# Low-rank gate products as one matmul each of 48 rows, narrow token tiles with both weight parts side by side, the second turn of o one unit up, a table load moved up

### Which function is being tuned?

```python
u = _rmsnorm(h, mix_pre_g[i])
proj = u @ w_in[i]
(nq, nkc, nvc, nks, nvs, nkw, nvw, ngate,
 gq, gk, gv, gdown, gog) = jnp.split(proj, split_points, axis=-1)
...
g_pre = (gdown @ gla_gate_up[i] + gla_gate_bias[i]).astype(jnp.float32)   # (1024 x 16) @ (16 x 256)
g_log = (jax.nn.log_sigmoid(g_pre) / GLA_GATE_NORM).reshape(B, S, GLA_HEADS, GLA_KEY_DIM)
...
mix = jnp.concatenate([o_nsa, o_gla], axis=-1) @ w_out[i]
h = h + _rmsnorm(mix, mix_post_g[i])

f = _swiglu(_rmsnorm(h, ffn2_pre_g[i]), ffn2_w_gate[i], ffn2_w_up[i], ffn2_w_down[i])
h = h + 0.5 * _rmsnorm(f, ffn2_post_g[i])
e = p[i] @ ple_proj[i]
gate = jax.nn.sigmoid(h @ ple_gate[i])
h = h + _rmsnorm(e * gate, ple_post_g[i])
```

### What does the change do?

The weight parts of slots 0 and 1, of slots 2 to 4 and of slot 5 now lie in one tensor each, so that a view can take the high and the low part of a unit together. For token tiles 0 to 2 each chunk of 128 input features takes two matmuls in place of three: the high part of u by both weight parts (288 columns), and the low part of u by the high weights (144 columns), added into the first 144; VectorE then scales both halves and adds them. `gdown` and `gla_gate_up` are split on VectorE into parts stacked to 48 rows (high, low, high of `gdown` against high, high, low of `gla_gate_up`), and each gate product is one float32r matmul over 48 rows; the first two stand later in tile `gv` 1. `gla_gate_up` is loaded three times, by GpSimd's queue. The second turn of o stands one unit earlier, and the load of Sqrt's table stands before the rounding of the last two units ahead of the norm.

```diff
@@ -185,6 +185,8 @@
         return "dve"
     if name in ("q", "gq", "gog"):
         return "act"
+    if name == "tok" and i < WT0:
+        return "dve"
     return "act" if v % 2 == 0 else "dve"
 
 
@@ -290,14 +292,13 @@
 
 
     ring_a = Region(ops_at, ops_end)
-    wa_hi = ring_a.take("wa_hi", [P, 2, UNIT], F32R)
-    wa_lo = ring_a.take("wa_lo", [P, 2, UNIT], F32R)
+    wa = ring_a.take("wa", [P, 4, UNIT], F32R)
     ring_b = Region(sums_at, ops_at)
     assert RING * HALF * 4 == 7 * 2048
-    wb = [ring_b.take(n, [P, UNIT], F32R) for n in ("wb_hi2", "wb_hi3", "wb_lo2", "wb_hi4", "wb_lo4", "wb_lo3")]
-    gup = ring_b.take("gup", [RANK, PAIRS * P])
+    wb = ring_b.take("wb", [P, 6, UNIT], F32R)
+    gup = ring_b.take("gup", [3 * RANK, PAIRS * P], F32R)
     keep = ring_b.take("keep", [P, SCAN])
-    wb += [ring_b.take(n, [P, UNIT], F32R) for n in ("wb_hi5", "wb_lo5")]
+    wb5 = ring_b.take("wb5", [P, 2, UNIT], F32R)
 
     x_at = ring_a.at
@@ -344,7 +345,7 @@
     qT = over_f.take("qT", [P, HEADS * P])
     gq = over_f.take("gq", [P, PAIRS, P])
     gd_at = over_f.at
-    gdT = over_f.take("gdT", [RANK, SEQ])
+    gdT = over_f.take("gdT", [3 * RANK, SEQ], F32R)
 
     q_tok = place("q_tok", [P, (HEADS + PAIRS) * P], F32, gd_at)
+
+    gd_parts = place("gd_parts", [P, NT, 3, RANK], F32R, over_x.at)
+    gup_raw = place("gup_raw", [3 * RANK, PAIRS * P], F32, over_x.at + size([P, NT, 3, RANK], F32R))
     gb = over_x.take("gb", [P, PAIRS, SEQ])
 
@@ -485,11 +491,14 @@
             sp.wait_ge(lo_ready, rounded(raw_before(u)))
         sp.dma_start(raw(u), A["weights"][u]).then_inc(raw_loaded[raw_slot(u)], 16)
 
+    def both_of(u):
+
+        i = u % SLOTS
+        hi, lo = [(0, 2), (1, 3), (0, 2), (1, 5), (3, 4), (0, 1)][i]
+        return (wa if i < 2 else wb if i < 5 else wb5)[:, hi:lo + 1:lo - hi, :]
+
     def slot_of(u):
-
-        i = u % SLOTS
-        hi, lo = {2: (0, 2), 3: (1, 5), 4: (3, 4), 5: (6, 7)}.get(i, (0, 0))
-        return (wa_hi[:, i, :], wa_lo[:, i, :]) if i < 2 else (wb[hi][:, :], wb[lo][:, :])
+        return both_of(u)[:, 0, :], both_of(u)[:, 1, :]
 
     def act_round(act, u, free=None):
@@ -1131,6 +1140,12 @@
             dst, src, scale = gv[:, i, :], PS[:, bank, :], own_rstd(i)
         else:
             dst, src, scale = gog[:, :], PS[:, bank, :], own_rstd(NT - 1)
+        if name == "tok" and i < WT0:
+            n = c1 - c0
+            eng.tensor_scalar(dst, src, scale, None, ALU.mult).then_inc(narrow_kept, 1)
+            eng.wait_ge(narrow_kept, i + 1)
+            eng.scalar_tensor_tensor(dst, PS[:, bank, n:2 * n], scale, dst, ALU.mult, ALU.add).then_inc(v_dve, 1)
+            return
         if engine == "act":
             eng.activation(dst, src, ACT.Silu if name == "gog" else ACT.Copy, scale=scale).then_inc(v_act, 1)
         else:
@@ -1356,9 +1371,10 @@
                     b = t - (LAST - 4)
                     act.wait_ge(*used(U_FFN2))
                     act.activation(e_sb[:, b * HALF:(b + 1) * HALF], PS[:, 6 + b, :], ACT.Copy).then_inc(e_kept, 1)
+            if u == U_GATE + SLOTS - 4:
+                act.activation(tok_stat[:, 1, PLE_NORM + 1:PLE_NORM + 2], eps[:, 0:1], ACT.Sqrt)
             act_round(act, u, used(u - SLOTS + 1))
 
-        act.activation(tok_stat[:, 1, PLE_NORM + 1:PLE_NORM + 2], eps[:, 0:1], ACT.Sqrt)
         bank_squares(FFN2_NORM, 2, used(U_GATE))
         tok_sqrt(FFN2_NORM, (tok_joined, 2), doubled=True)
@@ -1736,7 +1752,7 @@
 
         for i, k in enumerate(OUT_ORDER):
             u = U_OUT + i
-            if i == 4:
+            if i == 3:
 
                 turn_set(1, o_tok, (o_scaled, 2 * HEADS + 1))
+
+            pool.wait_ge(v_ready, V_AT["h", 1] + 1)
+            for i in range(3):
+                pool.dma_start(gup_raw[i * RANK:(i + 1) * RANK, :], A["gla_gate_up"]).then_inc(gup_loaded, 16)
             pool_late(pool)
 
@@ -2155,16 +2174,40 @@
 
             gx_, gb_ = [x[:, :, :].rearrange("p a b -> p (a b)") for x in (gx, gb)]
             by_chunk = [x[:, :, :].rearrange("p a (n c) -> p a n c", c=CHUNK) for x in (gx, gb)]
+
+            def split_gate_inputs():
+
+                for e, k in ((v_act, "act"), (v_dve, "dve")):
+                    tiles = [w for w in range(len(V_TILES)) if V_TILES[w][0] == "tok" and tile_owner(w) == k]
+                    dve.wait_ge(e, owner_rank(tiles[-1]))
+                dve.wait_ge(v_ready, V_AT["h", 1] + 1)
+                gd = tokv[:, :, TOK_AT["gdown"]:TOK_AT["gdown"] + RANK]
+                dve.tensor_copy(gd_parts[:, :, 0, :], gd).then_inc(gd_split, 1)
+                dve.tensor_copy(gd_parts[:, :, 2, :], gd)
+                dve.wait_ge(gd_split, 1)
+                dve.tensor_tensor(gd_parts[:, :, 1, :], gd, gd_parts[:, :, 0, :].bitcast(F32), ALU.subtract).then_inc(gd_split, 1)
+
+            def split_gate_weights():
+                dve.wait_ge(gup_loaded, 48)
+                dve.tensor_copy(gup[:, :], gup_raw[:, :]).then_inc(gup_split, 1)
+                dve.wait_ge(gup_split, 1)
+                low = slice(2 * RANK, 3 * RANK)
+                dve.tensor_tensor(gup[low, :], gup_raw[low, :], gup[low, :].bitcast(F32), ALU.subtract).then_inc(gup_split, 1)
+
             for v in range(len(BOTH), len(V_TILES)):
                 if tile_owner(v) == "bias":
                     bias_tile(dve, v)
                 empty_tile(dve, "dve", v)
+                if V_TILES[v] == ("tok", NT - 1):
+                    split_gate_inputs()
                 for u in ROUND_AT.get(v, ()):
                     dve_rest(dve, u)
+                if V_TILES[v] == ("tok", NT - 1):
+                    split_gate_weights()
                 if V_TILES[v] == ("gv", 0):
                     for h in range(2):
                         dve.wait_ge(gd_turned, h + 1)
-                        dve.tensor_copy(gdT[:, h * HALF:(h + 1) * HALF], PS[0:RANK, GD_BANKS[h], :]).then_inc(gd_kept, 1)
+                        dve.tensor_copy(gdT[:, h * HALF:(h + 1) * HALF], PS[0:3 * RANK, GD_BANKS[h], :]).then_inc(gd_kept, 1)
                 if V_TILES[v] == ("gv", 1):
                     for j in range(4):
                         pair, h = divmod(j, 2)
-            GATE_INPUTS_AT = {("gv", 1, 2): 0, ("gv", 1, 4): 1, ("gv", 1, 6): 2, ("gv", 2, 1): 3}
+            GATE_INPUTS_AT = {("gv", 1, 4): 0, ("gv", 1, 5): 1, ("gv", 1, 6): 2, ("gv", 2, 1): 3}
 
             def token_tile(dst, name, t, c0, c1, width, chunks=2):
@@ -2311,6 +2354,20 @@
                         mm = pe_.matmul(dst, a, b, start=(k == 0 and s == 0), stop=(k == KC - 1 and s == 2))
                 return mm
 
+            def narrow_tile(bank, t, c0, c1):
+
+                n = c1 - c0
+                for k in range(KC):
+                    unit, kk = UNIT_OF["tok" + str(k // 2)], k % 2
+                    if kk == 0:
+                        pe_.wait_ge(lo_ready, rounded(unit))
+                    x = [y[:, k, t * P:(t + 1) * P] for y in (u_hi, u_lo)]
+                    w = both_of(unit)[:, :, kk * TOKW + c0:kk * TOKW + c1]
+                    pe_.matmul(PS[:, bank, 0:2 * n].rearrange("p (a n) -> p a n", a=2), x[0], w, start=(k == 0), stop=False,
+                               skip_group_check=True)
+                    mm = pe_.matmul(PS[:, bank, 0:n], x[1], w[:, 0, :], start=False, stop=(k == KC - 1), skip_group_check=True)
+                return mm
+
             def compress(x):
 
                 n, i = divmod(x, NW1)
@@ -2330,7 +2387,7 @@
                 pair, h = divmod(j, 2)
                 if j == 0:
                     pe_.wait_ge(gd_kept, 2)
-                    pe_.wait_ge(small_loaded, 64)
+                    pe_.wait_ge(gup_split, 2)
                 if j == 3:
                     pe_.wait_ge(gx_ready, 1)
@@ -2369,7 +2426,10 @@
                         mm = pe_.transpose(PS[:, V_BANKS[v], c * P:(c + 1) * P], xT[:, 4 * i + c, OWN:SEQ], ident[:, :])
                 elif name == "tok":
                     c0, c1 = tok_cols(i)
-                    mm = token_tile(PS[:, V_BANKS[v], 0:c1 - c0], name, i, c0, c1, TOKW)
+                    if i < WT0:
+                        mm = narrow_tile(V_BANKS[v], i, c0, c1)
+                    else:
+                        mm = token_tile(PS[:, V_BANKS[v], 0:c1 - c0], name, i, c0, c1, TOKW)
                 else:
                     mm = token_tile(PS[:, V_BANKS[v], :], name, i if name == "gv" else NT - 1, 0, HALF, HALF)
                 mm.then_inc(v_ready, 1)
@@ -2386,9 +2446,10 @@
                 if (name, i) == ("gv", 0):
                     for w in (V_AT["tok", NT - 2], V_AT["tok", NT - 1]):
                         pe_.wait_ge(*bank_emptied(w))
+                    pe_.wait_ge(gd_split, 2)
                     for t in range(NT):
-                        mm = pe_.transpose(PS[0:RANK, GD_BANKS[t // 4], (t % 4) * P:(t % 4 + 1) * P],
-                                           tokv[:, t, TOK_AT["gdown"]:TOK_AT["gdown"] + RANK], ident[:, :])
```

(7 more changed lines are left out.)

### Where does the old version spend its time?

The page is one execution under the profiler, slowest core; times in us unless marked ns, Lnnn a source line. Parts: engine busy times, 40 slices in busy tenths (PEclk is TensorE's granted clock), DMA queues, the critical chain, the costliest instruction groups (busy, mean ns, idle before and its releaser), DMA issues.

```text
span 1055.6 us, 13071 instructions; the slowest of 8 cores (1052.1 to 1055.6 us)
## 1 busy us (share of the span) xinstructions
PE 1036.7 (98%) x4946; PEld 852.0 (81%) x4946; DVE 732.2 (69%) x1109; ACT 427.3 (40%) x684; POOL 3.6 (0%) x18
## 2 busy tenths in 40 slices
PE   8999999999999999999999999999999999989996
PEld 6878888888888888888888888877897776978885
DVE  6796766768576766767586666889622645699995
ACT  7663223231322223132322323543322455488885
POOL 1000000000000000000000000000000000000000
PEclk9999999999999999999999999999999999999998
DMA  8112112121121112121211113601563224699991
GB/s 261 41 40 80 44 56 61 41 73 31 57 61 46 54 54 67 41 61 41 60 60 40 61 40 97 202 1 41 168 187 90 60 81 163 187 299 334 328 341 48
DMA packets 32574, 108.13 MB, mean 102 GB/s; under 512 B 3688, under 2 KB 4480, under 8 KB 32256
## 3 DMA queue, kind: packets, MB, share of 16 engines
q1 hardware_dynamic: 32368, 107.25, 32.4%
q10 hardware_dynamic: 144, 0.05, 0.0%
HBM read 106.76 MB, written 0.52 MB: 102 GB/s over the span
## 4 chain that ended last, share of the span: by engine, by line
PE 90%; DVE 5%; ACT 2%; DMA 1%; issue 1%; SPq 0%; DVEq 0%; ACTq 0%
PE PS L847 36%; PE PS L869 22%; PE PS L1662 8%; PE PS L2311 7%; PE PS L2282 2%; PE PS L2260 2%; PE PS L817 2%; PE PS L2324 1%; PE PS L1806 1%; PE PS L1643 1%; PE PS L1607 1%; DMA x_first<-in_xt 1%; DVE wb_lo L504 1%; PE PS L666 1%; PE PS L1630 1%
## 5 line engine op out<-in xcount | busy, mean ns | idle before, releaser
L847 PE MATMUL PS<-x_op,r_hi 128*128 128x512 f32 x1120 | 344.8, 389 | 0.0
L847 PEld LDWEIGHTS PS<-x_op,r_hi 128*128 128x128 f32 x1120 | 210.3, 188 | 43.6
L847 PE MATMUL PS<-x_op,r_lo 128*128 128x512 f32 x560 | 217.8, 389 | 0.0
L869 PE MATMUL PS<-h_hi,r_hi 128*128 128x512 f32 x352 | 137.7, 391 | 0.8 <-ACT fT L957 0.5
L869 PE MATMUL PS<-h_hi,r_lo 128*128 128x512 f32 x352 | 137.0, 389 | 0.0
L869 PE MATMUL PS<-h_lo,r_hi 128*128 128x512 f32 x352 | 137.0, 389 | 0.0
L975 DVE TENSOR_TENSOR fT<-fT,PS 128x512 f32<-128x512 f32 x160 | 105.8, 682 | 36.3 <-PE PS L869 36.3
L847 PEld LDWEIGHTS PS<-x_op,r_lo 128*128 128x128 f32 x560 | 105.1, 188 | 21.8
L545 ACT ACTIVATE r_hi<-w_raw 128x512 fp32r<-128x512 f32 x108 | 66.8, 623 | 101.6 <-PE PS L869 87.5
L545 ACT ACTIVATE r_hi<-s_raw 128x512 fp32r<-128x512 f32 x80 | 49.2, 626 | 91.3 <-PE PS L869 33.6
L869 PEld LDWEIGHTS PS<-h_hi,r_hi 128*128 128x128 f32 x352 | 66.1, 188 | 15.7 <-ACT fT L957 0.9
(11 more groups left out here) (341 smaller groups left out, 1668.9 us busy)
## 6 DMA issues: line engine op xcount, KB each, us to landing
w_raw<-in_weights SPq DMA_DIRECT2D x112, 512.0 KB, 3.7
w_more<-in_weights SPq DMA_DIRECT2D x60, 512.0 KB, 10.9
xT<-in_xt SPq DMA_DIRECT2D x2, 2048.0 KB, 14.2
w<-in_cmp_w SPq DMA_DIRECT2D x16, 256.0 KB, 4.1
x_first<-in_xt SPq DMA_DIRECT2D x7, 512.0 KB, 10.9
early_gains<-in_early_gains SPq DMA_DIRECT2D x1, 1536.0 KB, 15.4
late_gains<-in_late_gains SPq DMA_DIRECT2D x1, 1024.0 KB, 11.0
w_raw<-in_weights SPq DMA_DIRECT2D x4, 128.0 KB, 5.8
```

Of the source, the lines that this page charges most:

```text
L847: mm = pe_.matmul(PS[:, bank, :], a, b, start=(OPENS[i] and j == 0 and s == 0), stop=(j == PAIRED - 1 and s == 2), skip_group_check=True)
L869: mm = pe_.matmul(PS[:, ring[r % 4], :], a, b, start=(c == 0 and s == 0), stop=(c == 1 and s == 2))
```

### How fast was the old version?

| | |
|---|---|
| median of 3 runs | 1057.81 us (1057.01 to 1058.52) |
| the profiled execution's own time | 1057.3 us |
| its span, slowest core (of 8: 1052.1 to 1055.6) | 1055.6 us |
| TensorE busy | 1036.7 us, 98% |
| VectorE busy | 732.2 us, 69% |
| ScalarE busy | 427.3 us, 40% |
| TensorE on the chain that ended last | 90% |
| VectorE, ScalarE, DMA on that chain | 5%, 2%, 1% |
| HBM traffic of the core | 106.76 MB read |

### What was expected?

TensorE was taken to bound the kernel nearly everywhere (98% busy, 90% of the chain of waits). The terms 1.7 + 4.0 - 0.3 + 0.7 + 0.1 = 6.2 us gave about 1051.6 us; predicted 1051.7, range 1049.5 to 1054.3 us.

### Did it help?

Change in run time: -0.44%.

The changed kernel takes 1053.17 us (median of 10 runs), the kernel before 1057.67 us in the same comparison. The ratio is 0.9956, with a 95% interval of 0.9945 to 0.9967: 4.7 us less (0.44% of 1057.67), between 3.5 and 5.8. The forecast was 1051.7 us in a range of 1049.5 to 1054.3. Two of the ten runs of the changed kernel, in which one die ran at a lower clock, are left out of the ratio.

The account below looks back on a forecast made before the run.

Parts of the forecast that it names:

- The gate products: Four gate products: each falls from about 1.25 us of TensorE's stream to about 0.23 us as one float32r matmul; saves 4.0 us.
- The narrow tiles: Token tiles 0 to 2: 0.75 us saved in tiles 1 and 2 each, 0.2 us in tile 0; together 1.7 us.
- VectorE's splits: Ahead of the rounding of a gv unit and the turned gdown's copy, both nearly late: 0.3 us given back.
- The turn of o: One unit earlier it hides a wait of 1.41 us; half counted, 0.7 us, because of the second FFN's weight stream.
- the feared wait: Near the second FFN's end, ScalarE's rounding waits for a load, with h2's split behind it; only 0.7 us of the turn counted.
- The table load: It leaves the norm's path, but VectorE's last rounding moves behind it: 0.1 us saved.

### Why was the prediction right in direction and size, and which terms were off?

The forecast was 6.2 us less than 1057.8 in a range of 1049.5 to 1054.3 us. Measured were 1053.17 us, which lies in the range, and 4.7 us less than the kernel before (3.5 to 5.8), an interval that doesn't reach the 6.2.

**The main cause.** About half of the gain, 2.55 us, comes from the four gate products. One took two passes of plain float32, about 1.25 us of TensorE's stream; as one float32r matmul over 48 rows it takes 0.62. The stretch of TensorE's stream that holds all four fell from 39.9 to 37.35 us (medians over the cores), and with the products alone put back it rose to 39.95 us, while that kernel, on another chip, stood only 0.16% below the kernel before (0.01 to 0.32%). Second is o's turn, 1.35 us, third the narrow tiles, about 1.1 us. That TensorE's stream sets the time is in line with this: on the slowest core VectorE got 2.6 us more to do, and the time fell.

**The gate products (predicted 4.0 us, measured 2.55): the step that failed.** The prediction said that a product of 512 columns takes "about the 0.23 us of its neighbours". It took 0.62 us. Its weights were loaded only at its own start, 0.32 us after that of the matmul before, and the next matmul's weights only at the next start, some 0.39 us of gaps in all. The prediction had counted the gaps around the old product of 16 rows in its 1.25 us and gave the new one none, without a reason. The cause of the gaps is that the product has 48 rows and its neighbours 128. With the same product padded by zeros to 128 rows the gaps vanished: its weights loaded under the matmul before, four matmuls with it among them took 0.91 us, and the stretch fell from 37.35 to 35.75 us. Why fewer rows open gaps no run shows. The Trainium skill, TensorEngine Tiling (Array Packing), section "Tiling Modes", says that changing the tiling mode drains TensorE, and its modes have 128, 64 or 32 rows. The trace is in line with that, with TensorE's weight load idle for 0.37 us ahead of the weights of a 48-row product and for 0.24 us ahead of the next ones, but doesn't show which mode a product ran in. The Trainium skill, TensorE: Matmul & The Clock Gate, section "Why this matters for your kernels", says that a single matmul over 32 rows takes the same time as one over 128. In a stream of 128-row matmuls, by the measurement, one over 48 rows doesn't: 0.62 us against 0.23.

**The narrow tiles (predicted 1.7 us, measured 1.1).** The arithmetic held: a chunk takes 0.24 us in place of 0.33, and a tile lost 8 x 0.09 = 0.72 us (the prediction wrote 0.75): 3.90 to 3.18 with the group behind it, on every core. That tile 0 would keep only 0.2 us was right at the median. What was mis-sized is what stands behind the tiles: on four of the eight cores tile 0, tile 2 or both were followed by waits of 0.6 to 1.55 us for a load of the compression's weights, where no core waited before. The load behind tile 0 has some 4 us from its issue until it is needed. On core 3 those were 4.1 us before, and it landed in time; in the changed kernel it took 4.5 us, and one behind tile 2 on another core 7.3, where the median load of these weights took 3.8. So these loads are slower than the median just here; how much they had to spare before, no view shows. With those products dealt out one tile later the waits behind tile 2 went away and the stretch grew no shorter (41.05 against 40.55 us), since TensorE then waited up to 1.6 us for the last weight unit of tile 0.

**VectorE's splits (predicted 0.3 us back, measured nothing).** They ran from 799.83 to 800.39 us and 808.02 to 808.74 us on core 3, ahead of work that TensorE waits for, and no wait followed in its list.

**The turn of o (predicted 0.7 us, measured 1.35).** The wait of 1.41 us was hidden whole. The prediction took half away, since the weight stream fills the DMA engines in the second FFN and ScalarE's rounding waits for a load near its end. The engines are full (0.99 of the stretch), but the stage took 97.35 us before and after, and no core waited there for the split of h2. With the turn put back alone, it was no shorter (98.45 us, against 97.65 to 98.05 for three kernels with the turn moved, on the same chip). On that chip, however, the feared wait exists: TensorE stood 0.2 to 1.9 us for the low part of h2, behind ScalarE's waits for loads, on 3 to 7 of the eight cores of each of these four kernels. It stands with the turn put back as well, so it is not the turn's price; whether the change as a whole pays for it on that chip is open, as no trace of the kernel before was taken there.

**The table load (predicted 0.1 us, measured about 0.1).** It wasn't tried alone. It left the norm's path; on core 1 the distance from the last dummy matmuls to the gate's first product went from 5.06 to 4.97 us. The stretch from there to the end lost 0.2 us at the median.

So errors offset each other in part: the products gave 1.45 us less and the tiles 0.6 less, the turn 0.65 more, and the splits cost 0.3 less than counted. That the 6.2 us came within 1 us of the sum of the parts is in part luck. The sum as it came out, 2.55 + 1.1 + 1.35 + 0.2 = 5.2 us, is inside the interval. The rest of the way to 4.7 is no more than the spread of the slowest core; which core that is differs from run to run.

### What carries over to other kernels?

Cost a small product by what it does to the stream around it, not by its columns: among matmuls of 128 rows, a product of 48 rows cost 0.62 us where the same one padded with zeros to 128 cost 0.23. When a stretch of TensorE gets shorter, look at every load that lands in it before counting the gain, since one that landed in time before can become the new wait. DMA engines that are 99% busy are not yet a limit; ask whether the engine that sets the time waits for them, and for how long, and ask it on more than one chip: the same stage ran without such a wait on one and with waits of up to 1.9 us on another.

### What was not expected of the hardware?

A wait of 1 to 1.5 us in the token tiles was followed, on some cores, by a spell at TensorE's lower clock that cost more than the wait. Core 3 of the kernel with the narrow tiles put back waited 1.03 us, up to 771.04 us. Its windows; columns: start and end, length, busy us of PE, PEld, DVE, ACT and POOL, then granted clock, DMA share, GB/s:

```profile
760.00:766.00 6.00, 5.99 (x31) 4.85 (x31) 2.36 (x2) 2.90 (x5) 0.00 (x0) 1.00 0.67 185
766.00:771.80 5.80, 4.77 (x40) 4.48 (x40) 3.05 (x3) 2.19 (x3) 1.57 (x3) 1.00 0.67 193
771.80:778.70 6.90, 6.90 (x34) 6.45 (x32) 0.00 (x0) 0.38 (x1) 0.00 (x0) 0.54 0.78 257
778.70:785.00 6.30, 6.30 (x39) 5.82 (x38) 2.02 (x3) 1.65 (x2) 0.00 (x0) 0.69 0.40 116
785.00:790.00 5.00, 5.00 (x39) 4.72 (x39) 1.72 (x2) 1.33 (x2) 0.00 (x0) 1.00 0.25 75
```

The granted clock was 0.54 of full and then 0.69, so most of that time at 1.2 in place of 2.4 GHz, and the tiles that take 3.9 and 4.5 us took 6.9 and 6.2. This core's span was 1059.0 us, and that of the three others of its die near 1050. Some 5 us of that are this stretch; 3 to 4 are the second FFN, where it waited 1.9 us for the low part of h2. The same level showed behind the final norm, where TensorE waits twice for the new activations: on three of the eight cores of the changed kernel (two before) the last part took 25.0 us in place of 23.5. Core 0 of the changed kernel, windows around its first gate matmuls:

```profile
1031.20:1034.60 3.40, 3.29 (x12) 2.94 (x13) 2.98 (x3) 2.60 (x3) 0.00 (x0) 0.59 0.00 0
```

Why one core's clock falls there and another's doesn't, with the same waits, no run here settles.
